# A hybrid decoder step on eight cores: the prompt in two tiles of 1024 tokens, no scratch copy of the weights, polyphase convolution, retention by head pairs

## The edit

The prompt is rewritten; the sample stage is kept but for its convolution and its weights.

- Two tiles of 1024 tokens in place of four of 512. A block of weights serves 1024 prompt tokens; SBUF is laid out anew, and merged, yv, zp share their place.
- No scratch tensors: every block, in both prompt tiles and in the sample stage, is loaded by GpSimd's DMA from the float32 weights with the cast on the way (four buffers, loads issued between GpSimd's other work).
- The convolution is polyphase: 4 phases of the time axis x 32 channels fill the 128 partitions, so that 9 matmuls of 256 columns replace the 31 of 512 for 32 channels and 1024 tokens (two of these groups share a bank). GpSimd builds the tap matrices in SBUF from a table; SyncE turns the operand into phases, and the result back, with 16 small DMAs for each 128 channels each way.
- LayerNorm's sums run on VectorE over the groups, with two short matmuls at the end; reciprocal roots are a power of -0.5 on GpSimd. The norms' transposes are bf16 in place of float32.
- Gate, scores and state update of retention run by pairs of heads, between the matmuls of the gate blocks g and s0.
- The feed-forward runs in four groups of up and down blocks, with the down sums added on VectorE.
- Sample stage: the convolution runs on VectorE, 31 multiply-adds for each of 8 groups of channels; two state buffers in place of three.

```diff
-NT = 512
+NT = 1024
 NTILES = T // NT
+NC = NT // 128
...
 
-    out = [("q", 0), ("q", 1), ("k", 0), ("k", 1), ("v", 0), ("v", 1), ("g", 0), ("g", 1), ("s0", 0), ("s0", 1)]
-    out += [("ga", 0), ("gg", 0), ("ga", 1), ("gg", 1)]
-    if u == NTILES - 1:
-        out += [("ga", 0, "tail"), ("gg", 0, "tail"), ("ga", 1, "tail"), ("gg", 1, "tail")]
-    out += [("qx", 0), ("s2", 0), ("qx", 1), ("s2", 1), ("s1", 0), ("co", 0), ("s1", 1), ("co", 1)]
-    out += [("out", 0), ("out", 1)] + [("up", j) for j in range(8)]
...
+    for j in range(2):
+        out += [("q", j), ("k", j), ("v", j), ("g", j), ("s0", j)]
+    out += [("qx", 0), ("qx", 1), ("s2", 0), ("s2", 1)]
+    out += [("s1", 0), ("co", 0), ("s1", 1), ("co", 1)]
+    out += [("out", 0), ("out", 1)]
+    out += [("up", 0), ("up", 1), ("up", 2), ("up", 3), ("dn", 0, 0), ("dn", 0, 1), ("up", 4), ("up", 5), ("dn", 1, 0),
+            ("dn", 1, 1), ("up", 6), ("up", 7), ("dn", 2, 0), ("dn", 2, 1), ("dn", 3, 0), ("dn", 3, 1)]
+    return [("p", u) + b for b in out]
 
 
...
     out += [("out", 0), ("out", 1)] + [("up", j) for j in range(8)]
-    out += [("dn", ch, fg) for ch in range(2) for fg in range(4)]
+    out += [("dn", fg, ch) for ch in range(2) for fg in range(4)]
...
-    scr_w = nc.dram_tensor("scr_w", [40, 128, 8 * 512], BF16, kind="Internal").ap()
-    scr_dg = nc.dram_tensor("scr_dg", [8, 128, CW * 128], BF16, kind="Internal").ap()
...
         def wblock(b):
-            s = slot_of(b)
-            if WI[b] < N_FIRST:
-                pe.wait_ge(wcast[s].s, wcast[s].at(b))
-            else:
-                pe.wait_ge(wld[s].s, wld[s].at(b))
-            return wbuf[s]
+            pe.wait_ge(wcast[slot_of(b)].s, wcast[slot_of(b)].at(b))
+            return wbuf[slot_of(b)]
...
+            def conv(cc):
+                a, us_ = Ab[cc % 2], up[(8 * u + cc) % 3]
+                pe.wait_ge(p_tap.s, p_tap.at(*P, "A", cc))
+                pe.wait_ge(upld[(8 * u + cc) % 3].s, upld[(8 * u + cc) % 3].at(u, cc))
+                if u == 0:
+                    pe.wait_ge(d_state.s, d_state.at("halo"))
+                else:
+                    pe.wait_ge(a_state.s, a_state.at(*P, "halo", cc))
+                for gp in range(2):
+                    key = P + ("cv", cc, gp)
+                    b, s, v = bank(key, d_out, *key)
+                    if v:
+                        pe.wait_ge(s, v)
+                    for gi in range(2):
+                        for m in range(MT):
+                            ins = pe.matmul(PS[b][:, gi * NP:(gi + 1) * NP], a[:, 2 * gp + gi, m, :],
+                                            us_[:, 2 * gp + gi, m:m + NP], start=m == 0, stop=m == MT - 1)
+                    ins.then_inc(mm.s, mm.hit(*key))
+
...
+            def retention_out(j, c):
+                key = P + ("o", j, c)
+                b, s, v = bank(key, d_out, *P, "gn", j, c, 1)
+                if v:
+                    pe.wait_ge(s, v)
+                pe.wait_ge(d_out.s, d_out.at(*P, "sc", j, c))
+                pe.wait_ge(a_out.s, a_out.at(*P, "v", j, c))
+                first = u == 0 and c == 0
+                for hh in range(2):
+                    h = 2 * j + hh
+                    if not first:
+                        pe.wait_ge(a_state.s, a_state.at(*(P if c else ("p", u - 1)), "S", c - 1 if c else NC - 1, h))
+                    o = PS[b][:, hh * HD:(hh + 1) * HD]
+                    ins = pe.matmul(o, sTb[c % 2][:, C(hh)], v_bf[:, c, hh * HD:(hh + 1) * HD], start=True, stop=first)
+                    if not first:
+                        for e in range(2):
+                            ins = pe.matmul(o, qT[:, 2 * hh + e, C(c)], Sbf[:, 2 * h + e, :], start=False, stop=e == 1)
+                ins.then_inc(mm.s, mm.hit(*key))
+                pe.wait_ge(a_out.s, a_out.at(*P, "kt", j, c))
+                for hh in range(2):
+                    key = P + ("kv", c, 2 * j + hh)
+                    b, s, v = bank(key, d_state, *P, "S", c, 2 * j + hh)
+                    if v:
+                        pe.wait_ge(s, v)
+                    for e in range(2):
+                        ins = pe.matmul(PS[b][:, e * HD:(e + 1) * HD], kt[c % 3][:, C(2 * hh + e)],
+                                        v_bf[:, c, hh * HD:(hh + 1) * HD], start=True, stop=True)
+                    ins.then_inc(mm.s, mm.hit(*key))
...
+                    key = P + ("ln",)
+                    b, s, v = bank(key, d_out, *P, "lnvar")
+                    if v:
+                        pe.wait_ge(s, v)
+                    pe.wait_ge(d_out.s, d_out.at(*P, "accQ", 7, 1))
+                    for k, acc in ((0, accS), (1, accQ)):
+                        for gi in range(2):
+                            ins = pe.matmul(PS[b][:, k * NP:(k + 1) * NP], onesb, acc[:, gi, :], start=gi == 0, stop=gi == 1)
+                    ins.then_inc(mm.s, mm.hit(*key))
...
+                rope_block("k", j)
+                for c in range(NC):
+                    token_group("v", j, c, (a_out, *P, "v", j, c))
+                kq(j, 0)
+                for c in range(NC):
+                    token_group("g", j, c, (a_out, *P, "g", j, c))
+                    if c + 1 < NC:
+                        kq(j, c + 1)
+                    retention_out(j, c)
+                    token_group("s0", j, c, (a_out, *P, "s0", j, c))
...
-                for jt in range(CW):
-                    ins = pe.matmul(PS[b], dgbuf[sl][:, jt, :], uT[:, cc, jt:jt + NT], start=jt == 0, stop=jt == CW - 1)
-                ins.then_inc(mm.s, mm.hit(*key))
...
-                pe.wait_ge(a_out.s, a_out.at(*key))
-                pe.matmul(PS[BSUM], ones_f, yv[:, cc, :], start=cc == 0, stop=cc == 7)
...
-                for jt in range(CW):
-                    ins = pe.matmul(PS[b][:, 0:NS], dgbuf[sl][:, jt, :], ext[:, cc, :, jt:jt + DS], start=jt == 0,
-                                    stop=jt == CW - 1)
-                ins.then_inc(mm.s, mm.hit(*key))
...
+        for jt in range(CW):
+            for cc in range(8):
+                y = yvs[:, cc, :].rearrange("p (a b) -> p a b", a=SB)
+                w = wch[:, cc, jt:jt + 1]
+                if jt == 0:
+                    dve.wait_ge(d_out.s, d_out.at("s", "ga", "col", cc))
+                    ins = dve.tensor_scalar(y, ext[:, cc, :, 0:DS], w, col(C_CB + cc), ALU.mult, ALU.add)
+                else:
+                    dve.wait_ge(d_out.s, d_out.at("s", "cv", cc, jt - 1))
+                    ins = dve.scalar_tensor_tensor(y, ext[:, cc, :, jt:jt + DS], w, y, ALU.mult, ALU.add)
+                ins.then_inc(d_out.s, d_out.hit("s", "cv", cc, jt))
...
         def loads(upto):
 
-            while nxt["w"] <= min(upto, N_FIRST - 1):
+            while nxt["w"] <= min(upto, len(WB) - 1):
                 i = nxt["w"]
                 nxt["w"] += 1
-                b, s = WB[i], i % 4
-                if i >= 4:
-                    pool.wait_ge(mm.s, mm.at(*last_of.get(WB[i - 4], ("kv", 0, 0))))
-                    if i - 4 >= N_KV:
-                        pool.wait_ge(wst[s].s, wst[s].at(WB[i - 4]))
+                b, s = WB[i], i % NW
+                if i >= NW:
+                    pool.wait_ge(mm.s, mm.at(*last_of.get(WB[i - NW], ("kv", 0, 0))))
                 pool.dma_start(out=wbuf[s], in_=wsrc(b), max_dma_last_dim=2048).then_inc(wcast[s].s, wcast[s].hit(b))
 
...
+        def root(key, c0, i):
+
+            pool.wait_ge(a_norm.s, a_norm.at(key, "ms"))
+            r = sml[:, c0 + 4 + i % 4:c0 + 5 + i % 4]
+            pool.tensor_scalar(r, sml[:, c0 + i % 4:c0 + i % 4 + 1], EPS, None, ALU.add).then_inc(p_norm.s, p_norm.hit(key, "ms"))
+            pool.wait_ge(p_norm.s, p_norm.at(key, "ms"))
+            pool.tensor_tensor(r, r, col(C_NHALF), ALU.pow).then_inc(p_norm.s, p_norm.hit(key))
+
+        def tap_matrices(u, cc):
+
+            for gi in range(4):
+                g = 4 * cc + gi
+                ins = pool.tensor_tensor(Ab[cc % 2][:, gi].rearrange("p m (c k) -> p (m c) k", k=32),
+                                         wtab[:, g, :].unsqueeze(2).broadcast_to([128, MT * PH, 32]),
+                                         chant.unsqueeze(1).broadcast_to([128, MT * PH, 32]), ALU.mult)
+            ins.then_inc(p_tap.s, p_tap.hit("p", u, "A", cc))
+
...
+                            pool.tensor_tensor(lnr, lnr, col(C_NHALF).broadcast_to([128, NP]), ALU.pow).then_inc(
+                                p_norm.s, p_norm.hit(*P, "lnr"))
...
+                for c in range(NC):
+                    mg = merged[:, c, H(j)]
                     key = P + ("g", j, c)
                     pool.wait_ge(a_out.s, a_out.at(*key))
-                    pool.tensor_tensor(merged[:, c, j * 512:(j + 1) * 512], ta[ta_of.get(key, 0)], rowbt[:, j * 512:(j + 1) * 512],
-                                       ALU.mult).then_inc(p_out.s, p_out.hit(*key))
+                    if j == 0:
+                        pool.wait_ge(zld[c % 2].s, zld[c % 2].at(u, c))
```

(191 more changed lines are left out.)

1951 lines of the change are left out of this document (970 added, 981 removed).

## What the kernel has to compute

```python
def _layer(x, ...):
    proj = _rmsnorm(x, g_mix) @ w_in            # 1024 -> 10240: q, k, v, g, glu (2 x 1024), q_xa, 3 gates
    o, s_new = _retention(rope(q), rope(k) / 16, v, s_ret, log_gammas)   # 4 heads x 256, chunks of 128
    ret_out = _standardize(o) * ret_gn_g * silu(g)
    u = a * sigmoid(gt)                          # a, gt: the two halves of glu
    y = depthwise_causal_conv(concat(conv_buf, u), conv_w) + conv_b      # width 31, 1024 channels
    conv_out = silu(_standardize(y) * ln_g + ln_b) @ w_conv_out
    xa_out = softmax(q_xa @ mem_k.T / 16) @ mem_v                        # 256 memory tokens, 4 heads
    merged = sigmoid(g0) * ret_out + sigmoid(g1) * conv_out + sigmoid(g2) * xa_out
    x = x + merged @ w_out
    x = x + square(relu(_rmsnorm(x, g_ffn) @ w_up)) @ w_down             # 1024 -> 4096 -> 1024
    return x, s_new, last 30 rows of concat(conv_buf, u)
```

## Baseline

| what | us |
|---|---|
| kernel, median of 3 runs | 2451.63 (2445.24 to 2453.95) |
| profiled execution, its own time | 2456.5 |
| span of its slowest core (8 cores: 2415.5 to 2455.0) | 2455.0 |
| last store of the first tile's rows begins after | 635 |
| sample stage begins (first wait for its rows) | 1994 |
| TensorE busy in the span | 1881.8 (77%) |
| ScalarE / VectorE / GpSimd busy | 749.9 / 684.7 / 353.5 |
| chain of waits by engine | PE 59%, DMA 21%, ACT 7%, DVE 6%, issue 5% |
| chain of the sample stage, its largest shares | DMA kst 19.4%, DMA wbuf from scratch 12.6%, PE 11.6%, DMA S32s 10.7% |

### Profiler output for the unedited kernel

One profiled execution on the slowest core, in us unless ns is written; L12 is line 12 of the kernel. 1 busy time (PEld: TensorE's weight loads), 2 busy tenths in 40 slices (PEclk: granted clock), 3 DMA queues, 4 the chain that ended last, 5 costly groups with the idle time before them and its releaser, 6 DMA issues.

```text
span 2455.0 us, 29326 instructions; the slowest of 8 cores (2415.5 to 2455.0 us)
## 1 busy us (share of the span) xinstructions
PE 1881.8 (77%) x9604; PEld 926.2 (38%) x9604; DVE 684.7 (28%) x1446; ACT 749.9 (31%) x1253; POOL 353.5 (14%) x376
## 2 busy tenths in 40 slices
PE   4476887877977988999698899959988944445565
PEld 2233333433443434444343444434334422234343
DVE  1215003320522033243303332350133123333211
ACT  1125124321142153313315332241333113444222
POOL 1142003110330021015001100600020001100120
PEclk9687998998988999999899999989999966555667
DMA  9599899999622413553044245503623358888866
GB/s 175 132 194 194 155 188 198 202 197 233 211 101 69 167 70 120 180 188 137 17 141 148 103 147 188 188 18 118 224 103 107 134 188 249 251 303 288 256 243 244
DMA packets 132285, 415.77 MB, mean 169 GB/s; under 512 B 9006, under 2 KB 79022, under 8 KB 105900
## 3 DMA queue, kind: packets, MB, share of 16 engines
q1 hardware_dynamic: 66732, 321.99, 38.3%
q0 software_dynamic: 63104, 83.53, 20.3%
q10 hardware_dynamic: 2304, 8.39, 1.0%
HBM read 389.40 MB, written 80.73 MB: 192 GB/s over the span
## 4 chain that ended last, share of the span: by engine, by line
PE 59%; DMA 21%; ACT 7%; DVE 6%; issue 5%; POOL 0%; DVEq 0%; SPq 0%; ACTq 0%; POOLq 0%
PE ps L347 33%; PE ps L515 9%; PE ps L653 8%; DMA kst<-ck 4%; DMA wbuf<-w_dn 3%; DMA wbuf<-scr_w 3%; DMA S32s<-sret 2%; DMA wbuf<-w_in 2%; DMA scr_w<-wbuf 1%; PE ps L523 1%; DMA srs<-S32s 1%; PE ps L358 1%; DMA dgbuf<-dgw 1%; DMA xin<-xp 1%; PE ps L525 1%
## 5 line engine op out<-in xcount | busy, mean ns | idle before, releaser
L347 PE MATMUL ps<-actT,wbuf 128*128 128x512 bf16 (+2 forms) x2944 | 568.0, 357 | 62.6 <-DVE merged L1366 16.0
L347 PE MATMUL ps<-wbuf,actT 128*128 128x512 bf16 (+1 forms) x1760 | 430.3, 402 | 70.2 <-ACT zT L1055 31.0
L347 PEld LDWEIGHTS ps<-actT,wbuf 128*128 128x128 bf16 x2944 | 264.6, 105 | 368.8 <-issue 121.3
L347 PEld LDWEIGHTS ps<-wbuf,actT 128*128 128x128 bf16 (+1 forms) x1760 | 180.7, 104 | 294.4 <-issue 119.3
L515 PE MATMUL ps<-uT,dgbuf 128*128 128x512 bf16 x992 | 227.3, 388 | 27.1 <-DVE uT L1385 15.1
L653 PE MATMUL ps<-wbuf,rT 128*128 128x512 bf16 x1024 | 231.9, 390 | 16.3 <-DMA wbuf<-w_dn 16.3
L653 PEld LDWEIGHTS ps<-wbuf,rT 128*128 128x128 bf16 x1024 | 102.0, 100 | 144.5 <-issue 31.0
L515 PEld LDWEIGHTS ps<-uT,dgbuf 128*128 128x128 bf16 x992 | 97.8, 99 | 153.5 <-issue 41.8
L358 PE MATMUL ps<-ident_f,xsb 128*128 128x128 f32 (+1 forms) x288 | 45.7, 318 | 120.6 <-ACT xsb L895 120.0
L1463 DVE SCALAR_TENSOR_TENSOR rT<-ps,ta 128x512 bf16<-128x512 f32 x128 | 88.6, 692 | 161.1 <-ACT ta L1091 161.1
L1091 ACT ACTIVATE ta<-ps 128x512 f32<-128x512 f32 x128 | 76.5, 598 | 181.9 <-PE ps L347 180.2
(11 more groups left out here) (223 smaller groups left out, 2081.9 us busy)
## 6 DMA issues: line engine op xcount, KB each, us to landing
wbuf<-scr_w SPq DMA_DIRECT2D x164, 1024.0 KB, 6.6
scr_w<-wbuf SPq DMA_DIRECT2D x40, 1024.0 KB, 10.1
dgbuf<-scr_dg SPq DMA_DIRECT2D x32, 992.0 KB, 6.2
wbuf<-w_in POOLq DMA_DIRECT2D x20, 1024.0 KB, 21.4
S32s<-sret SPq DMA_DIRECT2D x16, 1024.0 KB, 9.5
srs<-S32s POOLq DMA_DIRECT2D x16, 1024.0 KB, 7.9
kst<-ck SPq DMA_DIRECT2D x32, 512.0 KB, 5.8
vst<-cv SPq DMA_DIRECT2D x32, 512.0 KB, 6.0
```

The costliest lines, as they stand in the source:

```text
L347: ins = pe.matmul(out, lhsT(kc), rhs(kc), start=kc == 0, stop=kc == 7)
```

## Timing with the edit

The kernel now needs 6.0% less time.

The kernel takes 2302 us where it took 2453: a ratio of 0.9397, 95% interval 0.9371 to 0.9424.

A forecast was written before the change was run, and what follows sets the result against it. Before: first tile and sample stage DMA-bound, later prompt tiles TensorE-bound; after, GpSimd limits the prompt. Four times 384, plus 50 for start and memory projections and 20 for GpSimd, is 1606; plus 550 is 2156, forecast 2150 (2010 to 2310).

The forecast's parts named there:

- Convolution at 0.29 of its time, LayerNorm's sums almost free, bf16 transposes: 69 us for each 512 tokens.: Later prompt tiles: convolution saves 40 us, LayerNorm's sums 24, transposes and shorter waits 5, leaving 384 of 453 us.
- The first tile runs like the others once the scratch stores are gone.: Prompt: without scratch stores the first 512 tokens also take 384 us; four times that is 1536.
- GpSimd limits this; I add 20 us.: Prompt: a tap matrix takes GpSimd 3.3 us, 13 us for 128 channels beside 12 of matmuls; 20 us added, giving 1606.
- The sample's blocks at 6.2 us instead of 3.7: 100 us.: Sample stage: 40 blocks read as float32, 2 MB each, take 6.2 us (an estimate) instead of 3.7, costing 100 us.
- Two buffers and the convolution on VectorE add 30; the taps' loads return 40.: Sample stage: two state buffers and the VectorE convolution cost 30 us, dropped loads of taps save 40; stage 550 us.
- The rival that the forecast feared, loads that do not overlap at 21.4 us each: Sample stage: 40 blocks loaded without overlap make it 860 us and the kernel 2466; no chance was given.

## Afterwards

### Why the direction was right and the gain half of the forecast

The rewrite makes the kernel 150 us faster because TensorE has less to do in the prompt: its busy time there fell by 287 us, from 1635 to 1348 (the totals of 1881.8 and 1595.1 less the 247 of the sample stage in each), and the prompt itself by 315, from 1994 to 1679. The largest part is the polyphase convolution, 227.3 us of matmuls before and 72.7 after: for 128 channels and 1024 tokens it streams 36 x 256 columns where the old form streamed 62 x 512 (the 31 matmuls in the description of the change are those of 512 tokens). Made to stream three times its columns, which is 0.87 of what the old form streamed, the kernel took 107 us longer and its prompt 101. The matmuls of LayerNorm's sums come next, 67.8 us before and 4.2 after; that part, and the rest, stand on busy times alone, since no run put them back. The sample stage took 161 us back, 622 for 461.

```profile
L515 PE MATMUL ps<-uT,dgbuf 128*128 128x512 bf16 x992 | 227.3, 388 | 27.1 <-DVE uT L1385 15.1 <-DMA dgbuf<-dgw 12.0
```

The forecast was 2150 us, 302 less; 150 came. Of the 152 us between, 73 lie in the prompt (1679 us against a forecast 1606) and 72 in the sample stage (622 against 550). The prompt's 73 are one instruction that the sum had no term for. Point by point:

- *Convolution at 0.29 of its time, LayerNorm's sums almost free, bf16 transposes: 69 us for each 512 tokens.* Right. By busy times the convolution gave 39 us for each 512 tokens (forecast 40) and LayerNorm's sums with their waits 23 (forecast 24). With LayerNorm's root moved from GpSimd to ScalarE the prompt ended at 1605.9 us; the forecast's sum for it was 1606. That it agrees so closely is luck: the prompts of the eight cores of that run ended between 1580 and 1606 us, and no run shows that the 20 us added for GpSimd are what its other work costs.
- *The first tile runs like the others once the scratch stores are gone.* Right by the traces: the first 1024 tokens end at about 870 us and not at 1086, and the second 1024 take 809, where two tiles of 512 took 906; with the root on ScalarE it is 834 and 772. No run put the scratch stores back alone. One that reads each float32 block once more and writes it as bf16 from DRAM to DRAM during the prompt made the prompt 52 us longer.
- *GpSimd limits this; I add 20 us.* This is the step that failed in the prompt: it priced the wrong instruction. The tap matrices that it priced at 3.3 us each took 2.1 us in the median and 2.3 in the mean. The reciprocal root as a power over 256 columns was in the change and was put at nothing without a reason: it takes 41.2 us, twice, and TensorE stands still for 38 to 41 us of each. With the root on ScalarE (two instructions of 0.42 us and a table load of 1.28) the kernel took 2226.8 us, 75 less, and the prompt 73 less. With half of the small DMAs that turn z moved from SyncE to ScalarE instead, it took 2297.9 us and the stand-still stayed. The rate that the forecast had read for GpSimd, 727 ns for 256 elements, was that of an addition; the power is 57 times slower.
- *The sample's blocks at 6.2 us instead of 3.7: 100 us.* Right in size, though no row stood behind the 6.2, and the 3.7 was read from the loop over the memory caches: with the same loads from a bf16 copy the sample stage is 87 us shorter. In its last stretch 18 blocks took 140 us, 7.8 each, with DMA at 0.96, and 81 us, 4.5 each, from the bf16 copy, as in the kernel before.
- *Two buffers and the convolution on VectorE add 30; the taps' loads return 40.* This is the step that failed in the sample stage: a net gain of 10 us was forecast, and what the float32 loads leave of the 161 us is a loss of 74. A third buffer alone takes 24 us off the stage. Nothing shows that the taps' loads returned anything: the stretch that held them and the convolution grew from 81 to 101 us, and in the kernel before no matmul of that convolution waited for taps (its group, and what ended its idle time, in us and times, in the lines below), while TensorE waited 3.1 us in the whole stretch for blocks of weights. The convolution on VectorE is 31 steps for 8 groups of channels, 248 instructions of 64 columns in 49 us, and TensorE waits 48.2 us at the end of it; with bf16 blocks, and DMA at only 0.28, that stretch still took 105 us. That the operands were large and the engine busy made the loads look like a cost; only what waited for them could be returned.

The sample stage of the kernel before, matmuls with the tap matrices:

```profile
L822 PE MATMUL ps<-ext,dgbuf x248: 194/240/243, 2321.9 to 2364.2; 128*128 128x64 bf16 x124
...
  issue: 9.0, 8
  DVE ext L1610: 8.1, 8
```

The rival that the forecast feared, loads that do not overlap at 21.4 us each, did not come: it gave a sample stage of 860 us, which took 622, and in its last stretch a block came every 7.8 us. So of the 161 us that the sample stage grew by, 87 are the float32 loads and 24 the missing buffer, each by a run of its own, and that the two add up was not tried. Some 50 are left, about 20 of them in the convolution's stretch by the traces; no run has split them further, and their cause stays open.

### What to carry to other kernels

Price each new instruction by its own operation, not by its engine: look for the operations that the change brings and the profile has no row for (here a power on GpSimd), give them a wide price, and ask who stands still meanwhile. Loads that leave a stage give time back only if something in the old trace waited for them. A copy of the weights in a narrower type, each block in one piece, pays where DMA sets the pace, and making it costs where it delays loads that TensorE waits for: the same 40 blocks gained 87 us in one stage and lost 52 in the other.

### What the hardware showed that was not expected

- GpSimd's power takes 41,170 ns for 256 columns, 161 ns a column, and 567 ns for a single column with what each instruction costs at all; its sums and differences of 512 float32 columns take 1264 ns, 2.5 ns a column.
- VectorE operations with both inputs in SBUF took longer while GpSimd worked. In the second tile of the kernel after (start us, us, engine, line, operation) line 1376 takes 2.60 or even 10.02 us while the tap matrices are built, and 0.68 when GpSimd is idle; line 1359, with one input in PSUM, takes 1.28 us for two even while they are built:

```profile
931.70 10.02 DVE L1376 TENSOR_TENSOR accQ<-accQ,ta 128x512 f32<-128x512 f32 x1
941.65 2.60 DVE L1369 TENSOR_TENSOR accS<-accS,yv 128x512 f32<-128x512 f32 x1
944.17 2.60 DVE L1376 TENSOR_TENSOR accQ<-accQ,ta 128x512 f32<-128x512 f32 x1
...
948.73 1.28 DVE L1359 TENSOR_TENSOR yv<-ps,cvp 128x512 f32<-128x512 f32 x2
...
952.50 0.68 DVE L1376 TENSOR_TENSOR accQ<-accQ,ta 128x512 f32<-128x512 f32 x1
```

  GpSimd's part of the same stretch, idle from 950.8 to 957.2 us:

```profile
932.82 8.35 POOL L1814 TENSOR_TENSOR Ab<-wtab,chant 128x1152 bf16<-128x1152 bf16 x4
...
941.38 9.44 POOL L1814 TENSOR_TENSOR Ab<-wtab,chant 128x1152 bf16<-128x1152 bf16 x4 [0.22 <-PE ps L458]
957.21 7.17 POOL L1814 TENSOR_TENSOR Ab<-wtab,chant 128x1152 bf16<-128x1152 bf16 x3 [6.39 <-PE ps L458]
```

  The Trainium skill says so on the page "SBUF — State Buffer", section "Who interferes with whom": a VectorE instruction with two SBUF inputs contends with a GpSimd instruction that reads SBUF, and the ports that they share are an exclusive lock. The trace agrees in kind, with 10.02 us against 0.68; why that one instruction, recorded 1.1 us before four builds in a row, ended only after all four, no run here shows. By the list of waits it cost little here: TensorE waited 5.8 us in all for these sums.
- A DMA of 32 rows of 512 bytes keeps SyncE for 575 ns in the median and lands 1.8 us later, so that 16 of them are 9.2 us of issue for 128 channels.
- TensorE's granted clock is 0.74 of full speed in the stretch with the 40 us pause, after a stretch at 0.93, and 1.00 in the next one. In the 42 us of the pause itself, with TensorE busy for 5.9, it is 0.59, near the lower of its two levels (1.2 and 2.4 GHz). With the root on ScalarE the mean of the profiled cores rose from about 0.83 to 0.84.
